# The norm's row multiplied in twice instead of a residual scaled by its inverse, with the down projection's first operands and the kernel's end rearranged

**Profiler page.** One profiled execution on the slowest core, in us unless ns is written; L12 is line 12 of the kernel. 1 busy time (PEld: TensorE's weight loads), 2 busy tenths in 40 slices (PEclk: granted clock), 3 DMA queues, 4 the chain that ended last, 5 costly groups with the idle time before them and its releaser, 6 DMA issues.

```text
span 819.0 us, 16026 instructions
## 1 busy us (share of the span) xinstructions
PE 788.6 (96%) x5733; PEld 748.8 (91%) x5733; DVE 561.1 (69%) x1052; ACT 450.9 (55%) x856; POOL 439.9 (54%) x320
## 2 busy tenths in 40 slices
PE   7999999999999999999999999999999988989985
PEld 7987998888888999997999999999999988989985
DVE  5354367877778646566699766776766777868775
ACT  7462475666777325554564555555555664546461
POOL 3665963383114547541644445434553377999852
PEclk9999999999999999999999999999999999999997
DMA  8342422110035234330231322222222222122213
GB/s 256 108 141 86 158 93 68 35 47 26 28 110 188 78 104 129 103 129 2 76 112 71 104 69 85 102 102 102 102 68 86 102 73 83 52 104 92 78 39 116
DMA packets 26521, 75.92 MB, mean 93 GB/s; under 512 B 2896, under 2 KB 7448, under 8 KB 26328
## 3 DMA queue, kind: packets, MB, share of 16 engines
q1 hardware_dynamic: 25904, 74.28, 27.0%
q10 hardware_dynamic: 560, 0.88, 0.3%
HBM read 68.62 MB, written 6.53 MB: 92 GB/s over the span
## 4 chain that ended last, share of the span: by engine, by line
PE 76%; DVE 9%; issue 5%; POOL 4%; ACT 4%; DMA 1%; SPq 0%; DVEq 0%; ACTq 0%; POOLq 0%
PE ps L1174 12%; PE ps L1176 12%; PE ps L1175 12%; PE ps L650 11%; PE ps L651 10%; PE ps L652 10%; PE ps L809 2%; PE ps L827 2%; DVE tf L2279 1%; PE ps L1079 1%; ACT whi L1310 1%; POOL wlo L2761 1%; PE ps L668 1%; DVE wlo L2324 1%; DMA wraw<-w_front 1%
## 5 line engine op out<-in xcount | busy, mean ns | idle before, releaser
L1310 ACT ACTIVATE whi<-wraw 128x512 fp32r<-128x512 f32 (+3 forms) x150 | 112.8, 755 | 94.6 <-PE ps L1176 49.3
L2695 POOL TENSOR_TENSOR wlo<-wraw,whi 128x512 fp32r<-128x512 f32 x63 | 86.0, 1379 | 130.4 <-ACT whi L1310 130.3
L650 PE MATMUL ps<-hhi,whi 128*128 128x288 f32 x480 | 144.7, 302 | 5.8 <-DVE hlo L1851 5.5
L651 PE MATMUL ps<-hhi,wlo 128*128 128x288 f32 x480 | 143.2, 298 | 0.0
L652 PE MATMUL ps<-hlo,whi 128*128 128x288 f32 x480 | 143.1, 298 | 0.0
L2544 POOL TENSOR_TENSOR wlo<-wraw,whi 128x256 fp32r<-128x256 f32 (+2 forms) x83 | 90.1, 1113 | 84.2 <-ACT whi L1310 84.0
L1174 PE MATMUL ps<-hhi,whi 128*128 128x288 f32 x412 | 123.3, 299 | 10.3 <-DVE xb L2432 4.6
L1175 PE MATMUL ps<-hhi,wlo 128*128 128x288 f32 x412 | 122.8, 298 | 0.0
L650 PEld LDWEIGHTS ps<-hhi,whi 128*128 128x128 f32 x480 | 91.5, 191 | 7.5 <-DVE hlo L1851 5.5
L1176 PE MATMUL ps<-hlo,whi 128*128 128x288 f32 x320 | 94.6, 296 | 0.0
L651 PEld LDWEIGHTS ps<-hhi,wlo 128*128 128x128 f32 x480 | 91.3, 190 | 0.2
(11 more groups left out here) (367 smaller groups left out, 2218.6 us busy)
## 6 DMA issues: line engine op xcount, KB each, us to landing
wraw<-w_ff SPq DMA_DIRECT2D x44, 512.0 KB, 3.9
wraw<-w_front SPq DMA_DIRECT2D x41, 512.0 KB, 3.4
wraw<-w_down SPq DMA_DIRECT2D x16, 512.0 KB, 3.9
wraw<-w_down SPq DMA_DIRECT2D x8, 384.0 KB, 3.4
wraw<-w_front SPq DMA_DIRECT2D x7, 384.0 KB, 3.6
xa<-x_t SPq DMA_DIRECT2D x8, 288.0 KB, 5.0
xs<-x_t SPq DMA_DIRECT2D x7, 288.0 KB, 6.1
out_fox_k<-kt SPq DMA_DIRECT2D x4, 288.0 KB, 2.6
```

The lines of the kernel that those rows point to most:

```text
L650: nc.tensor.matmul(out, lh, rh, start=start, stop=False)
L651: nc.tensor.matmul(out, ll, rh, start=False, stop=False)
L1310: return nc.scalar.activation(out, src, func, **kw)
L2695: g.tensor_tensor(w_operand(1, j), src, f(w_operand(0, j)), ALU.subtract).then_inc(g_lo, 1)
```

**Old kernel.**

| | before |
|---|---|
| median time | 820.68 us |
| profiled execution | 820.99 us |
| its span | 819.0 us |
| TensorE busy | 788.6 us (96%) |
| VectorE busy | 561.1 us (69%) |
| ScalarE busy | 450.9 us (55%) |
| GpSimd busy | 439.9 us (54%) |

**Computes.**

```python
hf = rms_norm(x, g_ffn)
x = x + (jax.nn.silu(hf @ w_gate) * (hf @ w_up)) @ w_down
y = rms_norm(x, g_final)

def rms_norm(x, g):
    return x * rsqrt(mean(x * x, axis=-1) + 1e-6) * g
```

**Patch.**

- The hidden tiles carry the full norm: the gate is multiplied by `rstd` once more after silu (VectorE, in `early_hidden` and in `hidden`). The two reciprocals of `rstd`, the division of `xb` by it (GpSimd, one tile a window) and the start of the squares from the squared row go; the epsilon is added in the last root.
- Chunk 0 of the down projection: the high part of operand 0 lies in `pb`, and is made in window G-2 by ScalarE, its low part in window G-1 by GpSimd; turn 5 lies in `hhi` and is made by VectorE. GpSimd makes the low parts in another order, one of them between the weights' low parts. Chunk 1: turn 2 and the low parts 4 and 6 are VectorE's.
- In a window ScalarE makes the weights' high part 0 before silu; in the first one TensorE takes part 1 ahead of part 2.
- The end: squares of single tiles, with three tiles' columns summed by TensorE apart; the last columns wait tile by tile; the row is spread into a second bank too, copied out by ScalarE, and GpSimd multiplies tiles 4 to 7 of `x_low` and 6, 7 of `x_high` by it; five stores instead of six.

```diff
-    pbf, _ = place("pbf", [128, 4, HT], F32, c2)
     pb, c = place("pb", [128, 4, HT], F32R, c2)
-    stdr, _ = place("stdr", [128, T], F32, c)
     x4f, _ = place("x4f", [128, 4, HT], F32, c)
...
-        H_C12, H_SCALE, H_LOW, H_HIGH = 1, 2, 3, 4
+        H_C12, H_SCALE, H_AGAIN, H_LOW, H_HIGH, H_N = 1, 2, 3, 4, 5, 5
...
-        END_HI = [(LB, 0), (LA, 6), (LB, 1), (LB, 2), (LB, 4), (LB, 3), (LB, 6), (LB, 5)]
+        END_HI = [(LB, 0), (LA, 6), (LB, 1), (LB, 2), (LB, 4), (LB, 6), (LB, 3), (LB, 5)]
...
-        LOW_POOL = [(0, 0), (0, 2), (0, 1), (0, 3), (0, 5), (0, 6), (1, 0), (1, 2), (1, 1), (1, 4), (1, 3), (1, 5), (1, 6),
+        LOW_POOL = [(0, 0), (0, 2), (0, 1), (0, 3), (0, 5), (0, 6), (1, 0), (1, 2), (1, 1), (1, 3), (1, 5),
                     (2, 0), (2, 2), (2, 1), (2, 4), (2, 3), (2, 5), (2, 6)]
-        LOW_VEC = [(0, 4)]
-        HIGH = [(0, 0), (0, 2), (0, 1), (0, 4), (0, 3), (0, 5), (0, 6), (1, 0), (1, 2), (1, 1), (1, 4), (1, 3), (1, 5), (1, 6),
...
+            own = hhif if real else hhi
+            t1, t2, t4 = (((x4f, paf) if real else (x4r, pa)) + (own[:, 0:4, x_low],), (tl2f, th1f, tl1f) if real else (tl[2], th[1], tl[1]),
+                          (x4f if real else x4r, own[:, 0:4, x_low], th0f if real else th[0]))[c]
...
-        D_HI = [{0: hhi[:, 0:4, x_low], 2: hlo[:, 0:4, x_low], 1: th[0][:, :, :], 4: tl[0][:, :, :], 3: hhi[:, 4:8, x_low],
+        D_HI = [{0: pb[:, :, :], 2: hlo[:, 0:4, x_low], 1: th[0][:, :, :], 4: tl[0][:, :, :], 3: hhi[:, 4:8, x_low],
...
-        T_PLACE = [{}, {4: ff_used(G, 4), 2: ff_used(G, 3), 5: ff_used(G, 3)}, {4: used_at(3, 4), 2: used_at(3, 5), 5: used_at(3, 1)}]
-        D_PLACE = [{0: ff_used(G, 0), 2: ff_used(G, 0), 1: ff_used(G, 2), 4: ff_used(G, 2), 3: ff_used(G, 1), 5: ff_used(G, 1),
+        T_PLACE = [{5: ff_used(G, 0)}, {4: ff_used(G, 4), 2: ff_used(G, 3), 5: ff_used(G, 3)}, {4: used_at(3, 4), 2: used_at(3, 5), 5: used_at(3, 1)}]
+        D_PLACE = [{2: ff_used(G, 0), 1: ff_used(G, 2), 4: ff_used(G, 2), 3: ff_used(G, 1), 5: ff_used(G, 1),
...
-                for j in (2, 1, 4, 3):
+                for j in (1, 2, 4, 3) if only(q, 0) else (2, 1, 4, 3):
...
             def last_columns(half):
 
-                after(pe, e_acc, 6 + 2 * half)
-                after(pe, e_sq, 4 + 2 * half)
-                for n0, source in enumerate((sqacc[:, 0:T], hidf[:, 14, :], hidf[:, 15, :])):
+                after(pe, e_acc, 5 + 2 * half)
+                for n0, source in enumerate((sqacc[:, 0:T], hidf[:, 15, :], hidf[:, 14, :])):
+                    if n0:
+                        after(pe, e_sq, 4 if half == 0 else 5 + n0)
...
             def last_rows(half):
                 pe.wait_ge(n_rc, 6 + half)
-                for n in range(LAST_N):
-                    at = S_LRC + LAST_S[half] + n
-                    mm = nc.tensor.transpose(ps[:, 5 * half, LAST_W * n:LAST_W * n + LAST_W],
-                                             small[0:LAST_W, at:at + 1].to_broadcast([LAST_W, 128]), ident[0:LAST_W, 0:LAST_W])
-                mm.then_inc(n_row, 1)
+                for bank in (5 * half, 1 + 3 * half):
+                    for n in range(LAST_N):
+                        at = S_LRC + LAST_S[half] + n
+                        mm = nc.tensor.transpose(ps[:, bank, LAST_W * n:LAST_W * n + LAST_W],
+                                                 small[0:LAST_W, at:at + 1].to_broadcast([LAST_W, 128]), ident[0:LAST_W, 0:LAST_W])
...
                 op_high(6, q)
+                op_high(0, p)
                 if not only(q, 0):
                     gate_silu(back(q))
                 chain_copy(1, q)
-                op_high(0, p)
                 if last:
                     hidden_high(0, 1)
...
-                if only(q, G - 1):
+                if only(q, G - 2):
                     hidden_high(0, 0)
+                elif only(q, G - 1):
                     hidden_high(0, 2)
...
-            HIGH_AT = {(0, 6): ((0, 5), (0, 6)), (1, 0): ((1, 0),), (2, 1): ((1, 2), (1, 1)), (2, 3): ((1, 4),), (3, 1): ((1, 3),),
-                       (3, 5): ((1, 5), (1, 6)), (5, 0): ((2, 0),), (5, 1): ((2, 1),), (5, 5): ((2, 6),), (6, 1): ((2, 2),),
-                       (6, 3): ((2, 4),), (7, 1): ((2, 3),), (7, 3): ((2, 5),)}
+            HIGH_AT = {(0, 6): ((0, 5),), (0, 0): ((0, 6),), (1, 0): ((1, 0),), (2, 0): ((1, 4),), (2, 1): ((1, 2),), (2, 3): ((1, 1),),
+                       (3, 0): ((1, 6),), (3, 1): ((1, 3),), (3, 3): ((1, 5),), (5, 0): ((2, 0),), (5, 1): ((2, 1),),
+                       (5, 5): ((2, 6),), (6, 1): ((2, 2),), (6, 3): ((2, 4),), (7, 1): ((2, 3),), (7, 3): ((2, 5),)}
             for s in range(LA):
...
+            half_squares(4, 6, x_low, ((LA, "x2"), (LA, "x6")))
+            half_squares(6, 8, x_low, ((LB, "x6"),))
+            after(act, e_sq, 4)
+            for m in range(4, 8):
+                gains_on(m, x_low)
...
+            def last_row(half):
+                act.wait_ge(n_row, 7 + 2 * half)
+                activation(hidf[:, 8 + half, 0:HT], ps[:, 1 + 3 * half, 0:HT]).then_inc(n_rs, 1)
+
+            half_squares(4, 6, x_high, ((LA, "x7"),))
+            half_squares(7, 8, x_high, ((LB, "x5"),))
             last_root(0)
-            half_squares(3, x_high, ((LB, "x7"),))
+            half_squares(6, 7, x_high, ((LB, "x7"),))
+            last_row(0)
             last_root(1)
+            after(act, e_sq, 7)
+            gains_on(6, x_high)
+            gains_on(7, x_high)
+            last_row(1)
...
             def early_hidden(t):
                 dve.wait_ge(g_used, 2 * t + 2)
                 dve.wait_ge(s_silu, t + 1)
+                v.tensor_tensor(gt, gt, rstd[:, :], ALU.mult).then_inc(s_eg, 1)
+                dve.wait_ge(s_eg, t + 1)
                 v.tensor_tensor(halves(hidf[:, t, :]), two(2 * t + 1), halves(gt), ALU.mult).then_inc(s_hf, 1)
...
-            v.reciprocal(stdr[:, :], rstd[:, :]).then_inc(s_stdr, 1)
...
             def hidden(q):
                 reach(dve, s_silu, 3, 1, q)
+                v.tensor_tensor(gt, gt, rstd[:, :], ALU.mult).then_inc(w_hid, 1)
                 ff_done(dve, 5, q)
+                reach(dve, w_hid, H_AGAIN, H_N, q)
...
+            def hidden_turn(c, j):
+
+                turns_made(dve, c, TURNS[j] - 1)
+                if j in T_PLACE[c]:
+                    dve.wait_ge(g_used, T_PLACE[c][j])
+                src = D_SRC[c]
+                a, b = (src[6], src[4]) if j == 2 else (src[1], src[2])
+                v.tensor_tensor(src[j], a, b, ALU.subtract).then_inc(h_turn[0], 1)
...
+            window((0, None))
+            with dve.Fori(0, NW // 2 - 2) as i:
+                for e in range(2):
+                    window((1 + e, i))
+            window((G - 2, None))
+            window((G - 1, None))
+            hidden_turn(0, 5)
...
-                    v.reciprocal(rstd[:, :], rstd[:, :]).then_inc(s_stdr, 1)
+                    hidden_turn(1, 2)
+                elif s == 2:
+                    hidden_low(1, 4)
+                elif s == 3:
...
             reciprocals(0)
             x7(LB)
-            outputs(0, True)
+            outputs(0)
             reciprocals(1)
-            outputs(0, False)
-            outputs(1, True)
-            outputs(1, False)
+            outputs(1)
+            after(dve, e_sq, 5)
+            for m in (4, 5):
+                v.scalar_tensor_tensor(xb[:, m, x_high], xb[:, m, x_high], gain(G_FIN, m), ps[:, 5, 0:HT], ALU.mult, ALU.mult)\
+                    .then_inc(s_y, 1)
 
...
-            def x_divided(m):
-
-                if m == 0:
-                    pool.wait_ge(s_stdr, 1)
-                    pool.wait_ge(r_lo, 16)
-                    pool.wait_ge(r_hi, 16)
-                    pool.wait_ge(r_sq, 16)
-                    pool.wait_ge(x_hf, KT)
-                g.tensor_tensor(xb[:, m, :], xb[:, m, :], stdr[:, :], ALU.mult).then_inc(x_scaled, 1)
-
-            def square_start():
-
-                pool.wait_ge(w_hid, hid_at(21))
-                pool.wait_ge(s_stdr, 2)
-                g.tensor_tensor(sqacc[:, 0:T], rstd[:, :], rstd[:, :], ALU.mult).then_inc(x_init, 1)
-                pool.wait_ge(x_init, 1)
-                g.tensor_scalar(sqacc[:, 0:T], sqacc[:, 0:T], EPS * D / 128, 1.0, ALU.mult, ALU.mult).then_inc(x_init, 1)
...
-            TURN_AT = {12: 4, 13: 3, 14: 2, 15: 5}
+            TURN_AT = {12: 4, 13: 3, 14: 2}
             for n in range(NW + 1):
                 p = (n, None)
                 op_low(0, p)
+                if n == NW:
+                    hidden_low(0, 2)
                 op_low(1, p)
-                if 1 <= n <= KT:
-                    x_divided(n - 1)
-                elif n in TURN_AT:
+                if n in TURN_AT:
                     hidden_turn(0, TURN_AT[n])
+                elif n == G:
+                    hidden_low(0, 0)
                 elif n == NW:
-                    hidden_low(0, 0)
-                    hidden_low(0, 2)
```

(138 more changed lines are left out.)

35 lines of the change are left out of this document (16 added, 19 removed).

**After the run.** Change in run time: +1.2%.

| | before | after |
|---|---|---|
| median of 20 runs each | 820.45 us | 830.37 us |
| ratio, 95% interval | | 1.0118 (1.0111 to 1.0125) |
| span of the profiled run | 819.0 us | 828.8 us |

What follows compares the result with a forecast made beforehand. TensorE was taken as full in the up and gate windows, so gains lay only where its matmul count falls lower. 1.5 + 3.5 + 1.5 + 1.5 = 8.0 us off 820.7 gave 812.7 us, range 807.5 to 817.5.

Steps and rivals of the forecast that it cites:

- the one on the windows: Up and gate windows: TensorE full, VectorE busy only 6.63 of 10 us, so the second multiply's 0.76 us was held unlikely to cost.
- the strongest way to a slower kernel: Second multiply between silu and `hidden`: if VectorE's queue sets the window, 20 x 0.76 = 15.2 us more, 827.9 us; slower 0.04.
- The first window: Before its end TensorE makes 25 matmuls instead of 39, behind VectorE's reciprocal; removing that takes back 1.5 of 1.8 us.
- The seam between the last window and the down projection: Two stretches of 20 and 19 matmuls instead of 39, 5.0 us missing; 3.5 us back from two holes together.
- GpSimd's low part of operand 0: First hole at the seam, 2.4 us, should close because both parts of operand 0 are made one window before.
- The second hole: At the seam, a wait for VectorE's additions behind `hidden`, which holds one multiply more; 1.1 of its 2.6 us back.
- The down projection behind the seam: From 720 to 740 us TensorE is 3.3 us short while GpSimd is always busy; relieving GpSimd gives 1.5 us back.
- The end: After the last square, shorter column sums and outputs shared with GpSimd and ScalarE, though stores crowd together; 1.5 us back.
- The column sums: At the end, 18 small matmuls of 1.98 us after the last square become 3, about 0.4 us.

**Why the prediction was wrong.**

Forecast was 812.7 us, in a range of 807.5 to 817.5, from gains of 8.0 us; measured was 830.37 us against 820.45.

**The main cause.** TensorE works through 20 windows of gate and up, and in 18 steady ones it had no idle time. In each of them VectorE's queue runs from `gate_high` (the last addition to the gate) over the hidden tile to the sums of the weights' blocks; ScalarE makes high parts from these sums; and behind them in ScalarE's queue stands a copy out of PSUM that TensorE's sixth part of the window waits for. This chain had about 1.06 us to spare. Two parts of the change met in it. The second multiply by the norm's row is 0.75 us when alone, and by itself makes the sums 0.66 us late. ScalarE's high part 0, moved ahead of silu, lets GpSimd begin its low part 1.3 instead of 2.9 us after `gate_high`, so that it is running when the multiply begins, which then takes 1.25 us; the next GpSimd operation is running when the product behind it begins, which takes 1.34 instead of 0.45 us. The weights' sums come 2.08 us later, and each of 18 windows went from 11.17 to 12.18 us: 18.2 us. Neither part does that alone. With high part 0 put back behind silu in the changed kernel it took 812.71 us; with the multiply left out, 808.5 us; with the two GpSimd operations that lie beside the multiply and the product cut to 64 of 512 columns, 811.75 us. Put into the kernel before by themselves, the multiply gave windows of 11.27 us (825.57 us in all) and the move windows of 11.17 us (819.82), beside 820.51.

**The step that failed** was the one on the windows: I counted the multiply as 0.76 us into a queue busy 6.63 of 10 us, and held it free. Busy time was the wrong measure twice over. What a delay costs is set by the distance from the chain's end to TensorE's need, about 1.06 us, and not by the 3.4 us of idle time in ten. And the multiply was priced where no GpSimd work lay beside it; the move of high part 0, which decides what lies beside it, wasn't in the sum at all. A loss through the multiply had been named as the strongest way to a slower kernel, with 20 x 0.76 us and 827.9 us in all; a slower kernel had a chance of 0.04. That 827.9 is near 830.37 is luck: 15.2 us were put on the windows and 18.2 measured, and the mechanism was not "VectorE's queue sets the window". With ScalarE's copy moved ahead of the high parts that wait for VectorE, the same slow queue gave 17 of 18 windows of 11.17 us, and 815.43 us in all.

**The gains** were right in sum and wrong in place. They were put at 8.0 us and measured 8.4.
- The first window: 1.5 forecast, 3.1 measured (455.24 to 452.11 us), of which 0.6 us were there before anything changed. TensorE had two waits in this stretch, of 1.7 and 0.6 us, and the forecast counted the longer alone; both are gone. The reciprocal took 3.75 us of VectorE's queue ahead of the longer one. The new order of the first window's parts is in this figure too and wasn't tried apart.
- The seam between the last window and the down projection: 3.5 forecast, nothing measured. The wait of 3.1 us for GpSimd's low part of operand 0 went as forecast, but at the same place TensorE now waits 1.0 us for VectorE's product, and 2.2 us more for ScalarE's copy behind it. The second hole, a wait of 2.3 us for a VectorE addition to `xb`, of which 1.1 us were to come back, grew to 3.6 us. TensorE's waits for `xb` in the changed kernel:

```profile
PE ps L1173 <- DVE xb L2459: 4.8, 2, 3.6
```

In front of the late addition VectorE's queue has the three operations that follow, each with both inputs in SBUF, two of them under GpSimd's work (`hidlo` from 685.34 to 689.05 us, `wlo` to 690.82):

```profile
686.92 2.74 DVE L2381 TENSOR_TENSOR tmp<-tmp,rstd 128x576 f32<-128x576 f32 x1
689.59 1.78 DVE L2340 TENSOR_TENSOR wlo<-s,whi 128x512 fp32r<-128x512 f32 x1
...
691.90 0.74 DVE L2385 TENSOR_TENSOR tmp<-tmp,rstd 128x576 f32<-128x576 f32 x1
```

The forecast of the seam also counted the holes alone. Behind both holes of before, and behind the one of 3.6 us now (but not behind the 2.2 us), the granted clock fell from 2.4 to 1.2 GHz for some microseconds (mean 0.54 of full speed from 665.7 to 669.0 us in the kernel before). Two stretches before, then one of the changed kernel, where 5 us at the full clock hold 39 or 40 matmuls:

```profile
665.00:670.00 5.00, 4.27 (x21) 4.30 (x22) 2.17 (x4) 1.76 (x3) 5.00 (x3) 0.66 0.01 3
680.00:685.00 5.00, 5.00 (x29) 5.00 (x29) 3.58 (x8) 2.17 (x4) 5.00 (x3) 0.70 0.01 3
...
695.00:700.00 5.00, 5.00 (x28) 5.00 (x27) 3.56 (x9) 2.17 (x4) 5.00 (x3) 0.66 0.02 7
```

Summed from start to start of the matmuls, all that is over 0.133 us, the seam lost 9.0 us before and 9.1 us now. The multiply is the reason here too: with it left out of the changed kernel the seam lost 4.5 us.
- The down projection behind the seam: 1.5 forecast, 4.5 measured (by the same sum 7.9 us lost before, 3.4 now). From 720 to 740 us nearly all of the 3.0 us lost came back, not half. Which of its parts did it (fewer operations of GpSimd, their new order, low parts made by VectorE) wasn't tried.
- The end: 1.5 forecast, 1.1 measured, from the last addition to the span's end (12.2 to 11.1 us). The outputs were ready 5.3 us after the start of the last addition, before 8.4 us, but the stores then took 5.8 us to the span's end where they had taken 3.8. The last outputs of GpSimd (two operations, 3.98 us in one row) and of VectorE end together. The column sums still took 1.1 us after the last square (2.0 before), where 0.4 had been forecast: a third of 18 matmuls is 6, not 3.

```profile
819.00 3.98 POOL L2811 TENSOR_TENSOR xb<-xb,hidf 128x1152 f32<-128x1152 f32 x2 [1.03 <-ACT hidf L1311]
...
822.04 0.93 DVE L2556 SCALAR_TENSOR_TENSOR xb<-xb,gains,ps 128x288 f32<-128x288 f32 x2
```

With high part 0 put back, the rest of the change does bring its gains: 812.71 us, ratio 0.9904 to the kernel before. That this is the forecast's 812.7 is luck again: its windows still cost 2.0 us, and the other stages gain 10.2.

**What to carry to other kernels.**

To put one more operation into a periodic schedule, follow the chain behind it to the engine that sets the period and measure the slack there, at the wait that ends last; an engine's busy share doesn't show it. Here the slack was about 1.06 us in windows of 11.17 us, while VectorE stood idle for a third of the time. Price the operation by what GpSimd is doing when it starts, and look for instructions in an in-order queue that need only TensorE but stand behind ones that need the delayed engine. Where two parts of a change act on one chain, try each alone in the old kernel and take each out of the new one: singly they cost 0.10 and 0.00 us a window here, together 1.01.

**What the runs showed of the hardware.**

An operation of VectorE with two inputs in SBUF and one of GpSimd don't slow each other evenly: the one that starts second is held until the first is nearly over. In the changed kernel the multiply began 0.65 us before the end of a GpSimd operation and took 0.50 us longer (1.25 instead of 0.75 us); the product began 1.02 us before the end of the next and took 0.89 us longer (1.34 instead of 0.45); at the seam a multiply began 2.13 us before such an end and took 1.98 us longer (2.74 instead of 0.76). Over the eight traces, from 455 to 700 us, the multiplies by the row, the product and a low part of the weights (`wlo<-s,whi`) have 160 such overlaps; in each VectorE's operation grew by what was left of GpSimd's, less 0.12 to 0.15 us. The other way round VectorE's operation keeps its length and GpSimd's grows: 1.29 us became 1.70 behind a VectorE operation (`wlo`, 501.95 to 502.64 us) that had 0.54 us left. VectorE's product with one input in PSUM kept its 0.46 us in every run. With two of GpSimd's operations in a window cut to 64 columns the multiply and the product kept their 0.75 and 0.45 us.

The Trainium skill, "GPSIMD Engine Reference", section "Specifications", says that GpSimd's interfaces to SBUF are shared with VectorE, with contention for VectorE instructions that take two SBUF inputs. The traces agree: the multiply (0.75 to 1.25 us) has two such inputs, the product that kept 0.46 us has one.

I had not expected how much a start time matters: GpSimd does the same work in both orders, and beginning 1.5 us earlier, ahead of the multiply instead of during it, it took 0.92 us more out of VectorE's chain in each window.
